# Identity turns kept at the first rows of X, in the router and before the experts, left out of the dilated walk and of the even attention

### Which function is being tuned?

```python
def dilated_window_attention(q, k, v, slopes, window, dilation):
    ...
    s = jnp.einsum('bhrnqd,bhrnkd->bhrnqk', qb, kb, preferred_element_type=jnp.float32)
    ...
    p = jnp.exp(s - m)
    denom = jnp.sum(p, axis=-1, keepdims=True)
    o = jnp.einsum('bhrnqk,bhrnkd->bhrnqd', p.astype(v.dtype), vb, preferred_element_type=jnp.float32) / denom

def diff_attention(q, k, v, lam_params, subln_g, layer_idx):
    ...
    def blk(i):
        ...
        s = jnp.einsum('bqhcd,bshcd->bhcqs', qb, kr)
        p = jax.nn.softmax(jnp.where(mask, s, -jnp.inf), axis=-1)
        pd = p[:, :, 0] - lam * p[:, :, 1]
        return jnp.einsum('bhqs,bshe->bqhe', pd, vf)

def nsa_attention(q, k_cmp, v_cmp, k_slc, v_slc, k_win, v_win, gate_logits, pe, w1, b1, w2):
    ...
        return gb[..., 0:1] * o_c + gb[..., 1:2] * o_s + gb[..., 2:3] * o_w
```

### What was edited?

Two calls of `stay_awake` are taken out, that in the dilated walk (38 turns at four entries) and that in the even attention (36 turns at four entries). With a call go its transposes and its wait for the next bank. The calls in `pe_mix`, `pe_router` and `pe_blocks` stay, with 112 turns. Nothing else is moved.

```diff
@@ pe_dilated
     for what, e in walk(k.seq1):
-        stay_awake(k, {("apply", 8): 8, ("apply", 24): 14, ("turn", 28): 10, ("apply", 28): 6}.get((what, first_of(e)), 0))
         if not isinstance(e[0], Tile):
@@ pe_even_attention
     for what, e in walk(k.seq3):
-        stay_awake(k, {("score", ("ks", 3)): 10, ("turn", ("biased",)): 10, ("score", 26): 8,
-                       ("turn", ("few", 2)): 8}.get((what, first_of(e)), 0))
         if not isinstance(e[0], Tile):
```

### Where does the old version spend its time?

One profiled execution on the slowest core, in us unless ns is written; L12 is line 12 of the kernel. 1 busy time (PEld: TensorE's weight loads), 2 busy tenths in 40 slices (PEclk: granted clock), 3 DMA queues, 4 the chain that ended last, 5 costly groups with the idle time before them and its releaser, 6 DMA issues.

```text
span 2335.0 us, 28660 instructions
## 1 busy us (share of the span) xinstructions
PE 2235.6 (96%) x11957; PEld 1651.4 (71%) x11957; DVE 1014.3 (43%) x1852; ACT 716.4 (31%) x1251; POOL 104.3 (4%) x109
## 2 busy tenths in 40 slices
PE   8999999989989899899889999999999999999998
PEld 7876787774433344488656888888878778888887
DVE  5346464342333222433667643333532456333344
ACT  4335354310100000222567233133133462331330
POOL 2101011010000000000000100000000001000001
PEclk9999999999999999999999999999999999999999
DMA  5233242369999999732100332232142202322320
GB/s 201 89 129 100 101 159 89 121 239 420 427 426 427 427 427 427 291 105 82 50 34 2 125 110 91 92 106 90 50 151 85 72 2 73 108 91 98 101 91 36
DMA packets 107319, 370.30 MB, mean 159 GB/s; under 512 B 15233, under 2 KB 20737, under 8 KB 94385
## 3 DMA queue, kind: packets, MB, share of 16 engines
q1 hardware_dynamic: 104160, 361.58, 40.8%
q0 software_dynamic: 3024, 6.83, 0.8%
HBM read 368.32 MB, written 4.19 MB: 160 GB/s over the span
## 4 chain that ended last, share of the span: by engine, by line
PE 76%; DMA 9%; DVE 6%; issue 5%; ACT 3%; POOL 1%; SPq 0%; DVEq 0%; ACTq 0%; POOLq 0%
PE PB L478 52%; PE PB L1989 9%; PE PB L495 4%; PE PB L808 4%; DMA Z<-in_w_exp_gate 3%; PE PB L700 2%; PE PB L488 2%; DMA FH_raw<-in_w_exp_gate 1%; DMA FL_raw<-in_w_exp_gate 1%; DMA R<-in_w_exp_down 1%; DMA Z<-in_w_exp_down 1%; PE PB L824 1%; PE PB L705 1%; ACT nsp L734 1%; DMA scratch_h<-Z 1%
## 5 line engine op out<-in xcount | busy, mean ns | idle before, releaser
L478 PE MATMUL PB<-W,FH 128*128 128x512 f32 (+1 forms) x1792 | 553.1, 390 | 9.2 <-DVE FL L869 4.0
L469 DVE TENSOR_TENSOR W<-R,W 128x2048 fp32r<-128x2048 f32 (+2 forms) x130 | 291.6, 2244 | 602.7 <-ACT W L460 602.6
L460 ACT ACTIVATE W<-R 128x2048 fp32r<-128x2048 f32 (+2 forms) x130 | 243.8, 1876 | 639.1 <-PE PB L478 632.9
L478 PEld LDWEIGHTS PB<-W,FH 128*128 128x128 f32 x1792 | 328.9, 188 | 77.2 <-issue 6.1
L478 PE MATMUL PB<-W,hid 128*128 128x512 f32 x1536 | 349.4, 389 | 0.0
L478 PE MATMUL PB<-W,FL 128*128 128x512 f32 (+1 forms) x896 | 346.5, 387 | 0.0
L478 PEld LDWEIGHTS PB<-W,hid 128*128 128x128 f32 x1536 | 288.2, 188 | 59.7
L478 PE MATMUL PB<-FH,W 128*128 128x512 f32 (+1 forms) x1152 | 324.1, 366 | 1.3 <-DVE FL L594 1.2
L478 PEld LDWEIGHTS PB<-FH,W 128*128 128x128 f32 x1152 | 208.4, 189 | 37.3 <-issue 1.8
L478 PE MATMUL PB<-FL,W 128*128 128x512 f32 (+1 forms) x576 | 210.5, 365 | 0.0
L478 PEld LDWEIGHTS PB<-W,FL 128*128 128x128 f32 x896 | 168.2, 188 | 34.7
(11 more groups left out here) (351 smaller groups left out, 2596.0 us busy)
## 6 DMA issues: line engine op xcount, KB each, us to landing
R<-in_mlp_w_up SPq DMA_DIRECT2D x32, 1024.0 KB, 5.2
R<-in_mlp_w_down SPq DMA_DIRECT2D x32, 1024.0 KB, 4.9
Z<-in_w_exp_down SPq DMA_DIRECT2D x13, 2048.0 KB, 28.4
Z<-in_w_exp_up SPq DMA_DIRECT2D x12, 2048.0 KB, 34.3
R<-in_w_exp_gate SPq DMA_DIRECT2D x10, 2048.0 KB, 32.3
W_raw<-in_w_exp_up SPq DMA_DIRECT2D x10, 2048.0 KB, 31.4
R<-in_w_exp_up SPq DMA_DIRECT2D x9, 2048.0 KB, 30.9
R<-in_w_in SPq DMA_DIRECT2D x12, 1024.0 KB, 5.8
```

What stands on the lines that cost most here:

```text
L460: k.A.e.activation(w.splits[w.split_of[u]][0][:, at], w.rows(u)[:, at], ACT.Copy).then_inc(*(w.half_hi if part == 0 else w.hi).tick(u))
L469: k.V.e.tensor_tensor(wl[:, at], w.rows(u)[:, at], wh[:, at].bitcast(F32), ALU.subtract).then_inc(*(w.half_lo if part == 0 else w.lo).tick(u))
L478: ins = te.matmul(bank, l, r, start=(start and n == 0), stop=(stop and n == len(terms) - 1), skip_group_check=True)
```

### What were the times without the change?

| what | value |
|---|---|
| median of 3 runs | 2338.3 us |
| lowest and highest | 2334.13 and 2341.17 us |
| the profiled execution's own time | 2336.3 us |
| its span, first to last instruction | 2335.0 us |
| mean granted TensorE clock over the span | 0.989 |
| busy time of PE, PEld, DVE, ACT | 2235.6, 1651.4, 1014.3, 716.4 us |
| share of PE in the chain that ended last | 76% |

### What was expected?

PE, busy for 96% of the span, was taken to bound the kernel. The terms 0.8 + 1.6 + 0.8 - 1.1 gave +2.1 us, 2338.4 on the profiled execution and 2340.4 us on the median; range 2334 to 2348.

### What happened to the run time?

Change in run time: +0.3%.

The changed kernel takes 2343.85 us (median of 6 runs, 2338.52 to 2346.03); the kernel before, run beside it, takes 2334.91 us (6 runs, 2333.09 to 2341.17). The ratio is 1.003 with a 95% interval of 1.0019 to 1.004, so the change costs about 7.0 us (4.4 to 9.3), where the forecast had +2.1. The level, 2340.4 forecast against 2343.85, came out nearer than the step only because the median of the kernel before is 3.4 us lower over these six runs than over the first three of them, which were shown first. The range, 2334 to 2348, holds the time. The profiled execution of the changed kernel took 2343.91 us (span 2342.6 us), 7.6 us more than the profiled one of before; its mean granted clock is 0.984, against 0.989.

The account below looks back on a forecast made before the run.

Parts of the forecast that it names:

- Waits, queues, banks: Whole kernel: the change adds no wait, all banks stay as they were, no DMA or other engine's stream is touched.
- Third place: Dilated walk, gap of 2.7 us before 239.12 us: a new fall of the clock, half absorbed by slack, 0.8 us.
- the second place: Dilated walk, gap of 4.3 us before 229.87 us: a fall is already behind it, no second one, zero.
- Sixth: Even attention, gap of 2.4 us before 1169.71 us: a new fall of the clock without slack behind it, 1.6 us.
- The four smaller places: Gaps of 1.4 to 2.1 us before 178.32, 242.92, 1121.04 and 1212.46 us: together about one fall, 0.8 us.
- What a fall costs: One low stretch of the clock on PE costs between 0 and 0.77 + 0.85 = 1.62 us.
- The gain at the seventh place: Even attention, 1178.56 us: scores start 1.57 us earlier without the eight turns, of which 1.1 us reaches the chain.
- The rule on transposes: Skill page: transposes don't count for the clock as matmuls do; by it no new fall, -1.1 us. The forecast went against it.
- turns do nothing: Rival for both walks: turns don't affect the clock, only the gain at 1178.56 us counts; 2337.2 us, chance 0.14.
- all turns stand in the way: Faster rival: the turns delay PE in all eight places, 10.1 us in all; 2328.2 us, chance 0.03.
- Every gap falls at full price: Slower rival: six opened gaps in both walks each cost 1.62 us, 9.7 us in all; 2348.0 us, chance 0.13.
- the signs named for being wrong: Profile after: mean clock about 0.986, new low stretches behind about 239 and 1170 us and one more; other outcomes count against.

Follow-up runs that it names:

- even alone: The 36 turns of the even attention taken out of the kernel before, those of the dilated walk kept; 2338.98 us, ratio 1.0013.
- cut moved: The kernel before with all turns of both walks kept, 38 turns taken out in the router and ahead of the experts; 2339.9 us, ratio 1.002.

### Why was the prediction right or wrong?

**The missed term.** The step that failed is the one under "Waits, queues, banks": "no DMA and no other engine's stream is touched". PE's own stream is brought in by DMA (97 packets of 16.4 KB), and taking 70 instructions out moves the point at which the next packet is needed. It moved to 16 instructions behind the first turn after the branch that ends the experts, and that costs 5.0 us, over half of the whole. "The change adds no wait" is not quite so either: 24 semaphore instructions more are in PE's stream (579 for 555), six of them ahead of the branch. That the measured time still lies inside 2334 to 2348 is luck as far as the stop goes: no term of the forecast has it, and the upper end came from a rival with another reason. The trace of before shows that PE waits 1.92 us for "issue" at 984.39, so the place could have been seen; how near a block end lay could not be read from any row.

**The sum without it.** With the block end moved away by 12 turns, the changed kernel measures 1.0009, +2.1 us (0.0 to 4.2), on which the forecast of +2.1 lies by luck, as the terms show; the stretches give more, 4.1 + 0.5 = 4.6 us, just outside that interval, and which is nearer is not settled. Several of the forecast's terms were wrong and partly offset each other.

- *Which gaps fall.* Third place: taken as a fall, 0.8 us. In the seven profiles without its turns there is one fall, as in the seven with them. Behind the second place, idle for 4.19 us without its turns, the clock is low and the work late, and in six of the seven the third gap shrinks from the 2.7 us worked out to 1.67 to 2.15 us, with no fall behind it; in the seventh it kept 2.67 us and fell. What one low stretch does to the next gap was left out. At the second place itself the low stretch lasts 6.8 us in these six, and 3.4 us where it comes with the turns in; but in the four of the six without a fall at the first place the walk is only 0.05 to 0.23 us longer, so the forecast's zero there held. Sixth: taken as a fall, and it fell in 5 of the 6 profiles without its turns, in 0 of 8 with them. The four smaller places: "about one fall". Measured without the turns: first 2 of 7, fourth 0 of 7, fifth 3 of 6, eighth 5 of 5; with them none. So close to two falls, most surely at the eighth, whose gap of 1.66 us was counted among the mild ones.
- *What a fall costs.* "At most 1.62 us" is about right for one stretch of 3.4 us: the stretch around the first, the fifth and the eighth place is 1.3 to 1.65 us longer where they fell. The clock did not always come back after one stretch, though. In "even alone" it is low for 10 us behind the sixth place and again for 10 us behind the seventh; in the repeat of the changed kernel it is low for 24 us in a row. Windows, first of "even alone", then of the repeat:

```profile
1169.60:1179.60 10.00, 8.89 (x40) 7.75 (x41) 2.17 (x9) 3.77 (x9) 0.00 (x0) 0.50 0.34 127
1183.20:1193.30 10.10, 8.67 (x41) 6.93 (x40) 5.26 (x24) 5.71 (x28) 1.26 (x2) 0.50 0.00 1
```

```profile
1170.70:1194.40 23.70, 19.68 (x87) 15.84 (x88) 10.13 (x47) 11.29 (x40) 1.32 (x3) 0.50 0.17 63
```

PE was busy for 83 to 89% of these stretches and the clock stayed at its lower level of 1.2 GHz. The bound of 1.62 us, taken from a single stretch, was no bound.
- *The gain at the seventh place.* 1.1 us forecast, 0.15 us measured with the clock high, and none that shows in the median (1.0002). The changed kernel's profile did get 1.75 us back there, more than forecast, but so did the repeat of before, with its turns: -1.56 us. The profile that I read had a low stretch on just this place, and I took the price of that stretch for the price of the turns.

**The rule on transposes.** The forecast let turns count for the clock, by the 24 turns of the earlier trace rows, and the runs agree with that: 0 falls in 8 profiles with the sixth place's turns, 5 in 6 without; 0 in 9 and 5 in 5 at the eighth. The Trainium skill, page "TensorE: Matmul & The Clock Gate", section "Part 4: PE-mode transpose", has it the other way; by its rule taking the turns out would bring no fall, and here the measurement decides against it.

**The rivals.** That turns do nothing falls with those counts. That all turns stand in the way falls with the seventh place. "Every gap falls at full price" came nearest in the size of the step (+9.7), for a reason that it did not hold: three of its six places fell in the first profile, and the rest was the stop. Of the signs named for being wrong, the mean clock (0.986 forecast, 0.987 by the working given there, 0.984 found) pointed the right way, and new low stretches came, but not behind 239 us and in that profile not behind 1170 us.

### What carries over to other kernels?

When an edit adds or removes instructions ahead of a branch, look behind the branch for a new wait for "issue" that splits one group of equal instructions in two. If there is one, a few cheap instructions in an idle place ahead of the branch move it: judge the edit only after that, since here 5 of some 9 us came from how many instructions were taken out and not from what they did. A gain read off one place of one profile should be looked for in a second profile of the same kernel, because a low clock that happened to lie there looks the same as work in the way.

### What was not expected of the hardware?

- The stop behind the branch: 2.56 to 3.20 us idle in five profiles, on top of the 1.92 to 2.28 us that PE waits at the jump itself in all of them, and then the low clock for the turns that follow (24 in 5.22 us, where 32 take 3.68 us).
- A low clock may last: 3.4 us in most stretches, 10 and 24 us in the two shown, with PE busy for most of the time. In "cut moved", with 8 turns in the router in place of 24, it was low for 17 us in a row from 497 us on; that is one profile.
- The eighth place, with a gap of only 1.66 us, fell every time, while the third, with 1.67 to 2.67 us, fell once in seven. The length of a gap alone does not tell which one falls; what else decides stays open.
- Between 527 and 976 us, where the experts wait for transfers, profiles differ by up to 5 us (-4.69 to +0.30 against the first), with no edit there. Such scatter is why 2 us could not be settled here by medians of some ten runs.
